# Layer 1's queries and keys: products by head pairs, transposed or already transposed, spread to 96 rows a head by copies

### What does this kernel compute?

```python
z = h @ w_in                                   # (256, 416)
cq, ckv, kr = jnp.split(z, (256, 384), axis=-1)
q = (rms_norm(cq, q_norm_g) @ w_q_up).reshape(B, S, 16, 64 + 32)
q = jnp.concatenate([q[..., :64], apply_rope(q[..., 64:], cos, sin)], axis=-1)
kv = (rms_norm(ckv, kv_norm_g) @ w_kv_up).reshape(B, S, 16, 64 + 64)
k_rope = apply_rope(kr[:, :, None, :], cos, sin)
k = jnp.concatenate([kv[..., :64], jnp.broadcast_to(k_rope, (B, S, 16, 32))], axis=-1)
v = kv[..., 64:]
o = causal_attention(q, k, v, 96 ** -0.5)
x = x + o.reshape(B, S, 1024) @ w_out
x = x + hier_moe(rms_norm(x, ffn_norm), ...)   # 32 experts, 2 per token, 96 MB of weights a layer
```

### What does the change do?

The weights of the query product are loaded as two blocks, nope columns of all heads and rope columns of all heads; those of the key and value product as a key block and a value block. The query's rope part is one product of 512 columns a tile (`r`), rotated in one pass and transposed in four blocks of 128 rows (four heads each). Its nope part is made transposed, two heads to 128 rows (`n`); keys likewise, four heads a job. Copies move the rows of each head to their place in `qT1` and `kT1`, from other partitions where needed. Four jobs are late instead of six. Banks of PSUM are assigned by a table.

```diff
+        wkv = kv_up_raw.rearrange("p (k n) -> p k n", k=2)
+        wq_nope = stream_raw[1][:, 0:2 * NOPE * NH1].rearrange("p (c n) -> p c n", c=2)
+        wq_rope = stream_raw[1][:, 2 * NOPE * NH1:2 * QH * NH1].rearrange("p (c n) -> p c n", c=2)
...
-        proj1 = []
-        beside = {1: [("v", 0)], 2: [("v", 2)], 3: [("k", 0)], 4: [("k", 1)], 6: [("k", 2), ("k", 3)]}
-        for r in range(8):
-            proj1.append(("q", r))
-            if r >= 2:
-                proj1.append(("T", r - 2))
-            if r == 2:
-                proj1.append(("latents", 1))
-            proj1 += beside.get(r - 1, [])
-        proj1 += [("T", 6), ("T", 7)]
-
-        late = [("v", 1), ("v", 3)] + [("k", j) for j in range(4, 8)]
-
-        mm1 = [it for it in proj1 if it[0] in "qkv"]
-        kv_list = [it for it in mm1 if it[0] != "q"]
+        proj1 = [("r", 0), ("n", 0), ("latents", 1), ("n", 1), ("v", 0), ("T", 0), ("r", 1), ("n", 2), ("n", 3), ("T", 1),
+                 ("v", 2), ("k", 0), ("k", 1)]
+        late = [("v", 1), ("v", 3), ("k", 2), ("k", 3)]
+
+        BANK1 = {("r", 0): 0, ("n", 0): 1, ("n", 1): 2, ("v", 0): 3, ("r", 1): 5, ("n", 2): 0, ("n", 3): 1, ("v", 2): 2,
+                 ("k", 0): 3, ("k", 1): 0, ("v", 1): 2, ("v", 3): 3, ("k", 2): 2, ("k", 3): 3}
+        q_list = [it for it in proj1 if it[0] in "rn"]
+        kv_list = [it for it in proj1 if it[0] in "vk"]
...
-        WO_AT, WO_LOADS = [[0, 1], [1, 0]], [[3, 4], [6, 5]]
+        WO_AT, WO_LOADS = [[0, 1], [1, 0]], [[3, 4], [9, 5]]
...
-            load_stream(1, stream_raw[1][:, 0:2 * QH * NH1].rearrange("p (c n) -> p c n", c=2),
-                        od_w_q_up[0].rearrange("(c p) n -> p c n", p=P))
+            w_q = od_w_q_up[0].rearrange("(c p) (h d) -> c p h d", p=P, h=NH1)
+            for c in range(2):
+                load_stream(1, wq_nope[:, c].rearrange("p (h d) -> p h d", h=NH1), w_q[c, :, :, 0:NOPE])
+                load_stream(1, wq_rope[:, c].rearrange("p (h d) -> p h d", h=NH1), w_q[c, :, :, NOPE:QH])
             sp.wait_ge(b_done[0], jobs_before(0, QUARTS))
-            sp.dma_start(kv_up_raw, od_w_kv_up[0]).then_inc(kv_up_loaded, 16)
+            w_kv = od_w_kv_up[0].rearrange("p (h k d) -> p k h d", h=NH1, k=2)
+            for k in (1, 0):
+                sp.dma_start(wkv[:, k].rearrange("p (h d) -> p h d", h=NH1), w_kv[:, k]).then_inc(kv_up_loaded, 16)
...
-                            pe.wait_ge(qT_evac, 8)
+                            pe.wait_ge(qT_evac, 2)
+                            pe.wait_ge(qn_evac, 4)
...
-                wq = stream_raw[1][:, 0:2 * QH * NH1].rearrange("p (c n) -> p c n", c=2)
+                pe.wait_ge(stream_loaded[1], 16 * 8)
                 for what, i in proj1:
                     if what == "latents":
                         transpose_latents(1)
                         continue
                     if what == "T":
                         pe.wait_ge(q_roped, i + 1)
-                        if i >= 2:
-                            pe.wait_ge(qT_evac, i - 1)
-                        for j in range(4):
-                            m = tr(ps[4 + i % 2][0:QH, P * j:P * j + P], rot[i % 2][:, QH * j:QH * j + QH],
-                                   ident[:, :])
+                        if i == 1:
+                            pe.wait_ge(qT_evac, 1)
+                        for g in range(4):
+                            m = tr(ps[4][:, P * g:P * g + P], rot[i][:, P * g:P * g + P], ident[:, :])
                         m.then_inc(qrT_ready, 1)
                         continue
-                    j = mm1.index((what, i))
-                    if j >= 4:
-                        w4, i4 = mm1[j - 4]
-                        if w4 == "q":
-                            pe.wait_ge(q_roped, i4 + 1)
-                        else:
-                            pe.wait_ge(kv_evac, kv_list.index((w4, i4)) + 1)
-                    b = ps[j % 4]
-                    if what == "q":
-                        if i == 0:
-                            pe.wait_ge(stream_loaded[1], 16 * 5)
-                        t, g = divmod(i, 4)
-                        if i == 4:
-                            pe.wait_ge(cT_evac, 2)
+                    b = ps[BANK1[what, i]]
+                    if (what, i) in (("r", 1), ("v", 2)):
+                        pe.wait_ge(cT_evac, 2)
+                    if (what, i) == ("n", 2):
+                        pe.wait_ge(q_roped, 1)
+                    if (what, i) == ("n", 3):
+                        pe.wait_ge(qn_evac, 1)
+                    if (what, i) == ("v", 0):
+                        pe.wait_ge(kv_up_loaded, 32)
+                    if (what, i) == ("v", 2):
+                        pe.wait_ge(qn_evac, 2)
+                    if (what, i) == ("k", 0):
+                        pe.wait_ge(kv_evac, 1)
+                    if (what, i) == ("k", 1):
+                        pe.wait_ge(qn_evac, 3)
+                    if what == "r":
                         for c in range(2):
-                            m = mm(b[:, 0:4 * QH], cqT[:, c, P * t:P * t + P], wq[:, c, 4 * QH * g:4 * QH * g + 4 * QH],
-                                   start=(c == 0), stop=(c == 1))
+                            m = mm(b[:, :], cqT[:, c, P * i:P * i + P], wq_rope[:, c, :], start=(c == 0), stop=(c == 1))
+                        m.then_inc(qmm_ready, 1)
+                    elif what == "n":
+                        t, half = divmod(i, 2)
+                        for k in range(4):
+                            h = 8 * half + 2 * k
+                            for c in range(2):
+                                m = mm(b[:, P * k:P * k + P], wq_nope[:, c, NOPE * h:NOPE * h + P], cqT[:, c, P * t:P * t + P],
+                                       start=(c == 0), stop=(c == 1))
                         m.then_inc(qmm_ready, 1)
                     else:
-                        if (what, i) == kv_list[0]:
-                            pe.wait_ge(kv_up_loaded, 16)
-                        if (what, i) == kv_list[1]:
-                            pe.wait_ge(cT_evac, 2)
                         key_value_product(what, i, b)
 
             def key_value_product(what, i, b):
-                wkv = kv_up_raw.rearrange("p (h k d) -> p h k d", h=NH1, k=2)
                 if what == "v":
                     t, n = divmod(i, 2)
-                    m = mm(b[:, :], ckvT[:, P * t:P * t + P], wkv[:, 8 * n:8 * n + 8, 1, :], start=True, stop=True)
+                    m = mm(b[:, :], ckvT[:, P * t:P * t + P], wkv[:, 1, 512 * n:512 * n + 512], start=True, stop=True)
                 else:
                     for r in range(2):
-                        m = mm(b[0:NOPE, S * r:S * r + S], wkv[:, 2 * i + r, 0, :], ckvT, start=True, stop=True)
+                        h = 4 * i + 2 * r
+                        m = mm(b[:, S * r:S * r + S], wkv[:, 0, NOPE * h:NOPE * h + P], ckvT, start=True, stop=True)
                 m.then_inc(kvmm_ready, 1)
...
                     elif what == "T":
-                        t, g = divmod(i, 4)
                         act.wait_ge(qrT_ready, i + 1)
-                        nc.scalar.copy(qT1[0:QH, 4 * g:4 * g + 4, P * t:P * t + P],
-                                       ps[4 + i % 2][0:QH, :].rearrange("p (b s) -> p b s", b=4)
-                                       ).then_inc(qT_evac, 1)
-                    elif what != "q":
-                        key_value_out(what, i, ps[mm1.index((what, i)) % 4])
+                        for h in range(4):
+                            m = nc.scalar.copy(qT1[NOPE:QH, h::4, P * i:P * i + P],
+                                               ps[4][RR * h:RR * h + RR, :].rearrange("p (g s) -> p g s", g=4))
+                        m.then_inc(qT_evac, 1)
+                    elif what in "vk":
+                        key_value_out(what, i, ps[BANK1[what, i]])
 
             def key_value_out(what, i, b):
                 act.wait_ge(kvmm_ready, kv_list.index((what, i)) + 1)
@@ -1196,8 +1201,10 @@
                     t, n = divmod(i, 2)
                     nc.scalar.copy(vh[:, t, 512 * n:512 * n + 512], b[:, :]).then_inc(kv_evac, 1)
                 else:
-                    nc.scalar.copy(kT1[0:NOPE, 2 * i:2 * i + 2, :].rearrange("p h s -> p (h s)"), b[0:NOPE, :]
-                                   ).then_inc(kv_evac, 1)
+                    for r in range(2):
+                        m = nc.scalar.copy(kT1[0:NOPE, 4 * i + r:4 * i + 4:2, :],
+                                           b[NOPE * r:NOPE * r + NOPE, :].rearrange("p (j s) -> p j s", j=2))
+                    m.then_inc(kv_evac, 1)
...
-                for i in range(8):
-                    t = i // 4
-                    b = ps[mm1.index(("q", i)) % 4][:, 0:4 * QH].rearrange("p (h d) -> p h d", h=4)
-                    d = rot[i % 2][:, 0:4 * QH].rearrange("p (h d) -> p h d", h=4)
-                    dve.wait_ge(qmm_ready, i + 1)
-                    if i >= 2:
```

(36 more changed lines are left out.)

### What did one profiled run look like?

One profiled execution on the slowest core, in us unless ns is written; L12 is line 12 of the kernel. 1 busy time (PEld: TensorE's weight loads), 2 busy tenths in 40 slices (PEclk: granted clock), 3 DMA queues, 4 the chain that ended last, 5 costly groups with the idle time before them and its releaser, 6 DMA issues.

```text
span 697.4 us, 9472 instructions
## 1 busy us (share of the span) xinstructions
PE 622.4 (89%) x3448; PEld 296.7 (43%) x3448; DVE 190.1 (27%) x730; ACT 172.1 (25%) x451; POOL 13.0 (2%) x27
## 2 busy tenths in 40 slices
PE   7999998999966859699999999999999696789895
PEld 3444565454422414153435566465244142344421
DVE  2312367143111101112123566152212120111222
ACT  3010266253101000011123586263111110101113
POOL 3000000000000000000000200000000000000000
PEclk9999999999999889799999999999999897989998
DMA  9797564429999999999999634544899999999992
GB/s 317 243 368 271 204 250 162 201 102 391 383 421 419 420 422 420 423 421 420 411 401 423 255 146 167 242 174 188 279 418 417 414 422 422 422 419 421 421 399 99
DMA packets 55099, 230.42 MB, mean 330 GB/s; under 512 B 12944, under 2 KB 12944, under 8 KB 33808
## 3 DMA queue, kind: packets, MB, share of 16 engines
q1 hardware_dynamic: 54240, 229.74, 82.7%
q10 hardware_dynamic: 816, 0.11, 0.1%
HBM read 228.78 MB, written 1.05 MB: 330 GB/s over the span
## 4 chain that ended last, share of the span: by engine, by line
PE 62%; DMA 29%; SPq 3%; DVE 2%; ACT 2%; issue 2%; ACTq 0%; DVEq 0%
DMA weights<-in_moe_w_down 18%; PE ps L648 10%; PE ps L951 10%; PE ps L746 8%; PE ps L929 8%; DMA xs<-in_moe_w_down 6%; PE ps L957 4%; DMA weights<-in_moe_w_up 4%; PE ps L915 4%; PE ps L695 2%; SPq L388 2%; PE ps L668 2%; PE ps L836 2%; PE ps L694 1%; PE ps L711 1%
## 5 line engine op out<-in xcount | busy, mean ns | idle before, releaser
L929 PE MATMUL ps<-weights,scr 128*32 128x512 f32 x1088 | 122.0, 600 | 3.9 <-DMA weights<-in_moe_w_up 3.9
L951 PE MATMUL ps<-weights,scr 128*32 128x512 f32 x480 | 77.9, 690 | 44.0 <-DMA weights<-in_moe_w_down 28.1
L648 PE MATMUL ps<-weights,room 128*128 128x512 f32 x160 | 71.6, 604 | 0.8 <-DVE room L1349 0.8
L929 PEld LDWEIGHTS ps<-weights,scr 128*32 128x32 f32 x1088 | 34.1, 111 | 78.5 <-issue 76.7
L915 PEld LDWEIGHTS ps<-scr,vh 128*128 128x128 f32 x544 | 63.1, 192 | 9.6 <-issue 7.4
L957 PE MATMUL ps<-scr 128*128 128x512 f32 x136 | 63.4, 607 | 2.7 <-DVE scr L1585 1.6
L915 PE MATMUL ps<-scr,vh 128*128 128x128 f32 x544 | 63.9, 276 | 1.5 <-DVE scr L1548 0.8
L746 PE MATMUL ps<-weights,room 128*128 128x512 f32 x128 | 59.3, 594 | 0.0
L951 PEld LDWEIGHTS ps<-weights,scr 128*32 128x32 f32 x480 | 15.9, 121 | 83.3 <-issue 76.4
L648 PEld LDWEIGHTS ps<-weights,room 128*128 128x128 f32 x160 | 30.5, 194 | 37.1 <-issue 35.7
L1214 ACT ACTIVATE scr<-ps,gcol 128x128 f32<-128x128 f32 x68 | 19.4, 368 | 95.0 <-PE ps L915 95.0
(11 more groups left out here) (224 smaller groups left out, 632.5 us busy)
## 6 DMA issues: line engine op xcount, KB each, us to landing
weights<-in_moe_w_gate SPq DMA_DIRECT2D x56, 1024.0 KB, 14.9
weights<-in_moe_w_up SPq DMA_DIRECT2D x56, 1024.0 KB, 17.5
weights<-in_moe_w_down SPq DMA_DIRECT2D x48, 1024.0 KB, 16.9
weights<-in_ev_w_in SPq DMA_DIRECT2D x5, 2048.0 KB, 10.8
weights<-in_moe_w_down SPq DMA_DIRECT2D x16, 512.0 KB, 15.7
weights<-in_ev_w_out SPq DMA_DIRECT2D x2, 2048.0 KB, 7.4
xs<-in_moe_w_down SPq DMA_DIRECT2D x4, 1024.0 KB, 17.3
weights<-in_moe_w_gate SPq DMA_DIRECT2D x16, 256.0 KB, 6.2
```

What stands on the lines that cost most here:

```text
L648: m = mm(ps[4 + i % 4][:, :], hT[:, c, P * t:P * t + P], w[n % 2][:, c, :], start=(c == 0), stop=(c == C - 1), skip_group_check=True)
L929: m = mm(ps[6][SLOTS * e:SLOTS * e + SLOTS, :], xgT[:, c, SLOTS * e:SLOTS * e + SLOTS], w_gu[:, GU_AT[half][e // 2], e % 2, :, c, :], star ...
L951: m = mm(ps[4 + n][SLOTS * e:SLOTS * e + SLOTS, :], hidT[:, c, SLOTS * e:SLOTS * e + SLOTS], dn[e][c][n], start=(c == 0), stop=(c == FC - 1))
```

### What were the times without the change?

| | |
|---|---|
| median of 3 runs | 698.67 us (698.42 to 703.01) |
| the profiled execution, its own time | 699.11 us |
| its span | 697.4 us |
| mean granted TensorE clock | 0.958 |
| TensorE matmul busy | 622.4 us, 89% |
| VectorE busy | 190.1 us, 27% |
| ScalarE busy | 172.1 us, 25% |
| DMA | 230.42 MB, mean 330 GB/s; 55,099 packets, 12,944 under 512 B |
| chain that ended last | TensorE 62%, DMA 29%, SyncE's queue 3% |

### Faster or slower?

Change in run time: -0.65%.

| | before | after |
|---|---|---|
| median of 9 runs each | 700.01 us (696.49 to 703.01) | 695.20 us (693.20 to 696.81) |
| ratio, with its 95% interval | | 0.9935 (0.9910 to 0.9959) |
| the profiled execution, its own time | 699.11 us | 695.12 us |
| its span | 697.4 us | 693.4 us |

What follows compares the result with a forecast made beforehand. The prediction took TensorE to bound layer 1's projections, with the attention after them also dense in matmuls; 3.7 us from earlier first scores plus 1.3 us inside the attention made 5.0 us, giving 693.7 us, range 690.5 to 699.0.

Steps and rivals of the forecast that it cites:

- TensorE sets the pace in the projections, and time saved there reaches the end unshrunk: Layer 1's projections: TensorE bounds them and later expert-weight loads wait for it, so its 7.0 us less work should count.
- The wait for the first scores: Start of layer 1's attention: the first scores were to move from 401.0 to about 397.3, 3.7 us earlier.
- The transposes that go save 3.6 us: Layer 1's query projections: 32 transposes become 8 of the same size, at 0.60 us for four, saving 3.6 us.
- There is little idle time between the products before: Layer 1's projections in the kernel before: TensorE hardly idles from query products at 378.7 us to first scores at 400.98.
- ScalarE's copies gather behind the last transposes and TensorE idles some 2.6 us: Just ahead of the attention: nine copies, about 5.2 us after 392.0, end at 397.2; TensorE idles some 2.6 us.
- In the attention 1.7 us less work gives perhaps 1.3 us: Inside layer 1's attention: two late key jobs' saving of 1.7 us yields perhaps 1.3, as VectorE's chain comes close.
- The key products save 3.4 us of TensorE, half of it ahead of the attention: Layer 1's keys: sixteen products become eight, about 0.86 us pitch for two, saving 3.4 us, half before, half inside attention.
- The weights in 12,288 small pieces take at most 14 us and still land in time: Layer 1's weight loads: pieces of 128 and 256 bytes take at most 14 us; query weights land over 11 us early.

### Why was the prediction right, and where its terms were not?

The prediction said 693.7 us, 5.0 us less than the 698.67 us then known, in a range of 690.5 to 699.0. Measured are 695.20 us and a ratio of 0.9935, 4.5 us less (2.9 to 6.3). The main cause of the outcome is work taken off TensorE ahead of the attention, above all the 24 transposes that are no longer needed: with 24 transposes put back into the kernel after, the first scores came 2.62 us later and the kernel took 0.9992 of the time before (0.9977 to 1.0007); with the new queries alone, keys as before, it took 0.9938, the whole gain.

- *TensorE sets the pace in the projections, and time saved there reaches the end unshrunk.* Right for the work ahead of the last transposes, as the 24 put back show; not for the key products behind them, which ScalarE's copies outlast. The wait for the first scores, counted from the first query product, fell from 22.27 to 18.23 us, 3.7 had been forecast and 4.04 came. The time outside the stretch from the query products to the end of the attention was 634.7 us before and 634.0 after, but it scatters by 4.4 us between traces: that the saving reaches the end unshrunk is not shown to better than that.
- *The transposes that go save 3.6 us.* Mis-sized: 2.6 us. The row of four, 0.60 us, includes the end of the last, which overlaps with what follows; four take 0.44 us until the next product starts (395.01 to 395.45 before, where the next query product begins), and 24 put back cost 2.62 us.
- *There is little idle time between the products before.* Also off, in the other direction. The jobs ahead of the first scores, by their spacing, add up to 8 x 1.34 (queries) + 8 x 0.44 (transposes) + 2 x 0.86 (values) + 4 x 0.86 (keys) + 0.4 (latents) = 19.8 us, an estimate, of 22.27. Of the 2.5 us that are left, TensorE waited 0.75 us for VectorE's first rotation, and 0.77 us by the profile (0.96 us by the spacing) ahead of the first scores, until ScalarE's last copy ended at 400.89. Most of the rest, some 0.7 us, lies at the key jobs, which took more than 0.86 us. In the kernel before:

```profile
383.49 0.64 PE L850 MATMUL ps<-ident,scr 128*96 128x128 f32 x4 [0.75 <-DVE scr L1368]
...
399.82 1.07 ACT L1187 COPY weights<-ps 96x512 f32<-96x512 f32 x2
```

  The jobs after add up to 15.3 us without a gap between them (380.56 to 395.90, where the slot of the last one ends), and 2.9 us of waiting follow. So what the spacing does not account for hardly grew, from 2.5 to 2.9 us, where the forecast had set 2.6 us of idle time against almost none. That miss and the one of the transposes nearly cancel, which is luck.
- *ScalarE's copies gather behind the last transposes and TensorE idles some 2.6 us.* Right: 2.72 us. The forecast put the start of this row of nine copies 13.3 us behind the first query product and gave no working for it; measured are 12.96. With the one query copy and the two key copies moved to VectorE, the first scores came 1.24 us earlier.
- *In the attention 1.7 us less work gives perhaps 1.3 us.* This step failed: the attention became 0.72 us longer. The forecast had seen the idle time coming but not what it does to TensorE's clock, which fell to 1.2 GHz for 3.4 us: with products that nobody reads put into the gap, the first scores stayed where they were and the stretch shrank by 1.70 us. Without that loss the attention is 1.0 us shorter, near the forecast; with the new keys alone, at full clock, it was 1.0 us as well. Both terms behind this 1.0 us were larger than thought: 1.54 us of waits for ScalarE and VectorE came, so some 2.5 us of TensorE's time must have gone (an estimate, 0.98 + 1.54).
- *The key products save 3.4 us of TensorE, half of it ahead of the attention.* The size was too small: a job of two key products took 1.01 us to the next start before (392.61 to 393.62), not 0.86. And the half ahead of the attention brings nothing in the finished kernel, which the forecast's own row of copies implies: with the old keys put back the first scores came at 18.05 us in place of 18.23. ScalarE's nine copies set them either way, and the saving only made TensorE's wait longer, 2.72 in place of 0.67 us.
- *The weights in 12,288 small pieces take at most 14 us and still land in time.* The second half is right: the kernel before with its weights loaded in such pieces took 0.9993 of its time, and the stretch stayed at 62.74 us. The first is a little short: in the kernel after, 12,189 packets under 512 B passed from 361 to 377 us, in 16 us. The last of the query weights landed at 372.0 (issued at 365.8, 6.2 us to landing), 8.6 us ahead of the first query product where over 11 had been forecast.

The forecast's sum was 3.7 + 1.3 = 5.0 us; in the two traces it was 4.04 - 0.72 = 3.3 us. That the median's 4.5 us lies so near to 5.0 is therefore luck in part.

Whether the clock falls in every execution stays open. It fell in the profiled execution of the kernel after and not in that of the kernel with further transposes, behind the same wait of 2.72 us; the ratio of the kernel with the filled gap, 0.9938, is no better than the 0.9935 of the kernel after, with intervals of about 0.25% on either side. A loss of 1.7 us is 0.24%, too small to be seen so. Falls of this kind differ from execution to execution in places that no edit touched: in layer 0, where TensorE waits for expert weights at about 338 us, the clock went to 0.50 behind waits of 2.79 us (the kernel before with small pieces), 2.93 us (the kernel after with 24 further transposes) and 3.41 us (the kernel after with the gap filled), and stayed at 1.00 in the other five traces, behind 1.20 to 2.58 us. The median's 4.5 us against the 3.3 us of the two traces' stretches also lies inside that interval.

### What carries over to other kernels?

When an engine's work is cut, look at once for who stands behind it: here the queries alone were worth 4.2 us and the keys alone 2.6 us of the time up to the end of the attention, and both together 3.3 us, or 5.0 us where the clock stayed up. Nine copies of ScalarE then set the start of the attention while VectorE stood idle for much of them; three copies moved over were worth 1.2 us directly and 2.9 us with the clock that then stayed up. Take the cost of a short TensorE instruction from the distance to the next start, not from the length of its row. And price an idle gap of TensorE of some 2.7 us at more than its length, for the clock may fall behind it.

### What did the runs show that was not expected?

- TensorE's granted clock can fall after it has begun to work again: about 1.0 us into the attention, behind an idle time of 2.72 us, it went to 0.50 for 3.4 us. Behind the same idle time at the same place in another kernel it did not fall at all, and behind 1.48 us and 0.67 us neither.
- A copy of ScalarE with 512 elements takes the same time on 32 partitions (0.58 us), on 64 (0.59) and on 128 (0.59), also when it writes to other partitions than it reads: four copies of 32 rows cost four times the one of 96 rows before (0.58 us).
- Issuing the query weights in 8,192 pieces of 128 and 256 bytes held SyncE's queue for 16.89 us (0.55 before), and the packets of such pieces moved at about half the rate, 199 GB/s from 366 to 372 us in the kernel before with such pieces (419 without them), without a cost to the end that the runs show.
